# An expert-choice MoE stream: whole k-tiles per chunk, six gate and up banks, and 128-partition transposes

## The chip, the cores and the metric
One core of one Trainium2 chip runs the kernel. The metric is the device time of one launch in microseconds (us); the profile measures the span from the first to the last instruction of one execution. Lower is better.

## The reference
One step of a hybrid backbone on 640 tokens of width 1024 (512 latent, 128 context), all in fp32: a mixer (RG-LRU and retention heads, out projection), and then a mixture of 16 experts. Each expert takes its top 64 latent and top 16 context tokens:

```
cap = EC_CAPACITY_FACTOR * n // N_EXPERTS          # 64 latent, 16 context
probs = softmax(h @ router_w); gate, idx = top_k(swapaxes(probs, 1, 2), cap)
xs  = h[idx]                                       # 80 rows of 1024 per expert
hid = silu(xs @ wg) * (xs @ wu)                    # wg, wu: 1024 x 2048 per expert
ye  = (hid @ wd) * gate                            # wd: 2048 x 1024 per expert
out = zeros_like(h).at[idx].add(ye)
```

Gate, up and down of one expert are 8 MiB each, so the 16 experts read 384 MiB of weights once.

## The kernel before
The mixer, the router and the choice of tokens take the first 437 us. The rest is the expert stream, and the change is there.

**The chunks.** SyncE (SP) loads the expert weights in pieces of 1 MiB, 24 to an expert and 384 in all, into a ring of 18 buffers: 4 in the tensor `raw`, 10 in `late`, 4 in `arena`. Chunk number g can be issued once `x_used` shows that chunk g-18 has been multiplied. A gate or up chunk is half the columns (1024 of 2048) of two k-tiles of 128 rows: partition p reads two pieces of 4 KB that lie 1 MB apart, and the next partition's pieces lie 8 KB further. A down chunk gives partition p two neighbouring rows, 8 KB in one piece, and the next partition's lie 16 KB further (`expert_source`).

**The order.** `body_chunks` gives one expert's 24 chunks: the gate and up chunks of its second half of columns in pairs (8), down chunks of the first 1024 hidden rows (4), the next expert's first half of gate and up (8), the rest of down (4). All engines follow this order.

**TensorE (PE).** The 80 gathered rows stand turned in `xs_t`, 80 columns to a k-tile. A matmul takes 32 of these columns (16 for context) as stationary operand and streams 512 weight columns, and four of them fill the four column groups of 32 PSUM partitions. `gate_up` waits for both chunks of a pair and releases both behind the pair's last matmul; `down` takes one chunk. Both issue 12 matmuls for each chunk (288 for an expert, 4608 in all); fp32 makes two records of each. Gate and up of a half share banks 0 to 2 (3, 6 and 7 the first time), so PE must wait for `hid_rd` before the next half begins. Down sums in banks 4 and 5.

**The other engines.** ScalarE (`silu`) takes silu of the gate sums, VectorE (`hidden`) multiplies it by up and the router's weight, and `hid_turned` turns the product into `hidT` with 12 transposes of 32 partitions by 256, twice for an expert. VectorE also turns and modulates the next expert's gathered rows (`gathered`). GpSimd gathers the rows of an expert from `xn2_rows` and scatters its result into `f_rows` by indirect DMA. The first gather waits for the stores of `xn2_rows` and then for `slot_tok`, the list of tokens, which is picked out with small matmuls at L1105 to L1109.

The waits that hold PE in the stream, by line: L1132 is the first matmul of a gate and up pair, L1149 and L1154 are down.

Of the kernel before, what the change touches and what calls it, by code (L numbers as in the profile page):

```python
# [20 lines left out]
ALU = mybir.AluOpType  # L21
# [3 lines left out]
P = 128  # L25
# [35 lines left out]
PER_E = 24  # L61
N_BODY = N_EXP + 8
FIRST_BANKS = (3, 6, 7)
# [15 lines left out]
def build(nc, x_ctx, x_lat, vectors, state_ret, ada_w, ada_b, norm_mix_post, norm_ffn_post, w_in, lru_wa, lru_wi,  # L79
# [20 lines left out]
    gate = sb("gate", [P, 2])  # L100
# [28 lines left out]
    gates = region(18640, NEXP)  # L129
# [24 lines left out]
    v_b, pick = region(14688, NEXP), region(14720, NEXP)  # L154
# [7 lines left out]
    sgl = region(16384, 2, 512)  # L162
    hid = region(17408, 2, 512)
    hidT = region(7168, KT * SLOTS + 64)
# [60 lines left out]
    gate_rd, xs_m = sem("gate_column"), sem("gathered_scaled")  # L225
# [18 lines left out]
    def expert_source(e, kind, b, part):  # L244
# [8 lines left out]
    def body_chunks(last):  # L253

        def pair(b, nxt):

            return [(kind, b, part, nxt) for part in range(4) for kind in "gu"]

        def rows(b):

            return [("d", b, half, 0) for half in range(2)]

        if last:
            return pair(1, 0) + rows(0) + rows(1) + rows(2) + rows(3)
        return pair(1, 0) + rows(0) + rows(1) + pair(0, 1) + rows(2) + rows(3)

    FIRST_CHUNKS = [(kind, 0, part) for part in range(4) for kind in "gu"]
# [23 lines left out]
    def expert_chunk(n, e):  # L291

        return n - N_EXP + e * PER_E

    def load(sp_e, n, e, src):
        g = expert_chunk(n, e)
# [4 lines left out]
        sp_e.dma_start(ring[g % RING].rearrange("p (k n) -> p k n", n=D), src).then_inc(ring_in[g % RING], 16)  # L301
# [21 lines left out]
    def expert_landed(pe, n, e):  # L323

        g = expert_chunk(n, e)
        before = len(LANDING) // RAW if g % RING < RAW else 0
        pe.wait_ge(ring_in[g % RING], 16 * (before + g // RING + 1))
        return ring[g % RING].rearrange("p (k n) -> p k n", n=D)

    def turned(last, p, j):  # L330

        buf, at = (xs_t, 0) if last and p else (arena, 7168)
        return buf[:, at + j * SLOTS:at + (j + 1) * SLOTS]

    def expert_used(eng, n, e):

        eng.wait_ge(x_used, e * PER_E + (n - N_EXP + 1))

# [39 lines left out]
    def _(sync):  # L378
# [17 lines left out]
        def first_loads(some):  # L396
            for i in some:
                kind, b, part = FIRST_CHUNKS[i]
                load(sync, N_EXP + i, 0, expert_source(0, kind, b, part))

        def body_loads(e, some):
            for i in some:
                kind, b, part, nxt = body_chunks(e == LAST)[i]
                load(sync, N_BODY + i, e, expert_source(e + nxt, kind, b, part))

# [3 lines left out]
        first_loads(range(0, RAW))  # L409
        used(sync, N_EXP - 3)  # L410
        first_loads(range(RAW, RAW + 2))
        used(sync, N_EXP - 1)
        first_loads(range(RAW + 2, 8))
        body_loads(0, range(4))
# [5 lines left out]
        body_loads(0, range(4, LATE + RAW - 8))  # L420
# [6 lines left out]
        body_loads(0, range(LATE + RAW - 8, PER_E))  # L427
        for e in range(1, LAST):
            body_loads(e, range(PER_E))
        body_loads(LAST, range(PER_E - 8))  # L430

# [13 lines left out]
    def _(act):  # L445
# [274 lines left out]
        def silu(n, e, own, p, banks=(0, 1, 2)):  # L720

            expert_used(act, n, e)
            if not (isinstance(own, int) and own == 0 and p == 0):
                act.wait_ge(hid_rd, 4 * own + 2 * p)
            for b in range(2):
                nc.scalar.activation(sgl[64:128, b, :], psum[banks[b]][0:64, :], ACT.Silu).then_inc(sl_ev, 1)  # L726
                at = slice(32 * b, 32 * b + CAP_C)
                nc.scalar.activation(sgl[at, 0, :], psum[banks[2]][64 + 32 * b:64 + 32 * b + CAP_C, :], ACT.Silu).then_inc(sl_ev, 1)

        silu(N_EXP + 7, 0, 0, 0, FIRST_BANKS)  # L730

        def body(e, pr2, last):
            for i, (kind, b, part, nxt) in enumerate(body_chunks(last)):
                if kind == "u" and part == 3:
                    silu(N_BODY + i, e, e + nxt, b)
                if kind == "d" and b == 3 and part == 1:
                    expert_used(act, N_BODY + i, e)
                    if not isinstance(e, int) or e:
                        act.wait_ge(f_add, 16 * e)
                        act.wait_ge(ye_rd, 4 * e)  # L740
# [29 lines left out]
    def _(pe):  # L770
# [392 lines left out]
        def body(e, pr2, last):  # L1163
            for i, (kind, b, part, nxt) in enumerate(body_chunks(last)):
                n, own = N_BODY + i, e + nxt
                if kind == "g" and part == 0:
                    if nxt:
                        pe.wait_ge(xs_f, own)
# [683 lines left out]
```

## Time and profile before

| | us |
|---|---|
| three executions: median (lowest, highest) | 1478.9 (1472.89, 1480.43) |
| span of the profiled execution | 1472.7 |
| first matmul of the expert stream | 437.12 |
| last matmul of the expert stream ends | 1443.53 |
| PE waits for chunks in the stream | 10.2 |
| one expert on PE without waits | 61.80 |

The profile holds a span and no total for its own execution. The lowest of the three executions is 0.2 us above that span and the median 6.2 us, so the profiled execution's own time lies between 1472.9 and 1478.9 us as far as these figures tell. A PE that is busy in the profile need not be at its peak, since matmuls overlap; what the stream is worth is read from the time between like matmuls. The DMA share is the mean busy share of 16 DMA engines and can be slightly over 1.

### The profile page before, as it was taken

The page shows a single profiled execution, that of the slowest core. Times are in us where ns is not written, and L with a number is a line of the kernel's source. Part 1 is how long each engine was busy: PE and PEld are TensorE (multiplying, and loading weights), DVE is VectorE, ACT ScalarE, POOL GpSimd, SP SyncE. Part 2 cuts the span into 40 slices and gives each one's busy share as a digit, 9 for nine tenths or more (in the row PEclk, how much of TensorE's full clock was granted, in tenths as well). Part 3 has the DMA queues.
Part 4 walks back from the last instruction along what each step waited for, and adds up shares of the span by engine and source line. Part 5 has one row for each costly group of instructions (what it writes and reads, how often), then busy time and mean ns, then how long its engine had stood idle before and what let it go on. Part 6 is the DMA issues. An engine that isn't in the chain of part 4 may idle for free.

```text
span 1472.7 us, 25199 instructions
## 1 busy us (share of the span) xinstructions
PE 1365.7 (93%) x11028; PEld 591.2 (40%) x11028; DVE 670.5 (46%) x1235; ACT 278.1 (19%) x466; POOL 123.5 (8%) x76
## 2 busy tenths in 40 slices
PE   4899999979949999999999999999999999999992
PEld 3687776647823333333333333333333333333330
DVE  4546654442554353544535345353452534335344
ACT  5323454221510111011110101101010110101012
POOL 1222421211000000000000000000000000000000
PEclk9899999999959999999999999999999999999996
DMA  9521121676589999999999999999999999999984
GB/s 351 182 90 57 57 72 33 225 278 235 192 320 402 413 396 412 395 397 413 397 412 397 396 412 392 414 393 395 412 393 411 391 406 395 393 413 387 409 342 152
DMA packets 124275, 479.82 MB, mean 326 GB/s; under 512 B 11534, under 2 KB 13834, under 8 KB 107788
## 3 DMA queue, kind: packets, MB, share of 16 engines
q1 hardware_dynamic: 115234, 458.79, 79.3%
q0 software_dynamic: 3072, 10.49, 3.0%
q10 hardware_dynamic: 5866, 8.99, 2.0%
q8 instruction: 87, 1.43, 0.4%
q14 instruction: 16, 0.13, 0.0%
HBM read 464.59 MB, written 13.64 MB: 325 GB/s over the span
## 4 chain that ended last, share of the span: by engine, by line
PE 75%; DMA 10%; issue 6%; DVE 5%; ACT 2%; POOL 1%; SPq 0%; ACTq 0%; POOLq 0%; DVEq 0%
PE bank L1132 27%; PE bank L1137 14%; PE bank L1149 14%; PE bank L1154 7%; DMA late<-in_exp_up 3%; PE bank L369 3%; PE bank L371 3%; PE bank L370 3%; DMA raw<-in_w_out 2%; DMA arena<-in_exp_up 2%; DMA raw<-in_exp_up 2%; DMA raw<-in_ada_w 1%; PE bank L837 1%; PE bank L784 1%; PE bank L924 1%
## 5 line engine op out<-in xcount | busy, mean ns | idle before, releaser
L1132 PE MATMUL bank<-late,xs_t 128*32 128x512 f32 x1040 | 248.2, 594 | 7.2 <-DMA late<-in_exp_up 7.1
L1134 PE MATMUL bank<-late,xs_t 128*32 128x512 f32 x1040 | 246.0, 594 | 0.0
L1636 DVE SCALAR_TENSOR_TENSOR arena<-bank,gate,arena 64x512 f32<-64x512 f32 x64 | 73.3, 1145 | 288.0 <-ACT arena L726 286.0
L1588 DVE STREAM_TRANSPOSE arena<-arena 32x256 f32<-32x256 f32 x372 | 161.8, 435 | 71.9 <-PE bank L1154 66.1
L726 ACT ACTIVATE arena<-bank 64x512 f32<-64x512 f32 x64 | 37.7, 588 | 781.8 <-PE bank L1137 781.0
L1149 PE MATMUL bank<-late,arena 128*32 128x512 f32 x1280 | 153.0, 592 | 0.0
L1137 PE MATMUL bank<-late,xs_t 128*16 128x512 f32 x1040 | 137.8, 596 | 0.0
L1132 PEld LDWEIGHTS bank<-late,xs_t 128*32 128x32 f32 x1040 | 68.4, 110 | 161.3 <-issue 161.2
L1588 DVE STREAM_TRANSPOSE xs_t<-arena 32x256 f32<-32x256 f32 x192 | 83.5, 435 | 104.9 <-DMA arena<-xn_rows,slot_tok 102.1
L1132 PE MATMUL bank<-raw,xs_t 128*32 128x512 f32 x512 | 123.5, 599 | 3.1 <-DMA raw<-in_exp_up 2.2
L1134 PE MATMUL bank<-raw,xs_t 128*32 128x512 f32 x512 | 122.4, 600 | 0.0
L1132 PE MATMUL bank<-arena,xs_t 128*32 128x512 f32 x496 | 117.9, 592 | 0.9 <-DMA arena<-in_exp_up 0.9
L1134 PE MATMUL bank<-arena,xs_t 128*32 128x512 f32 x496 | 116.9, 592 | 0.0
L1770 POOL DMA_INDIRECT f_rows<-arena,slot_tok x16 | 22.8, 1426 | 970.7 <-ACT arena L745 970.7
L1154 PE MATMUL bank<-late,arena 128*16 128x512 f32 x640 | 84.3, 592 | 0.0
L1149 PEld LDWEIGHTS bank<-late,arena 128*32 128x32 f32 x1280 | 45.5, 110 | 92.8 <-issue 92.8
L369 PE MATMUL bank<-w_lo,act_hi 128*128 128x512 f32 x192 | 78.1, 407 | 1.8 <-DVE act_lo L1434 1.8
L370 PE MATMUL bank<-w_hi,act_lo 128*128 128x512 f32 x192 | 75.3, 392 | 0.0
L371 PE MATMUL bank<-w_hi,act_hi 128*128 128x512 f32 x192 | 75.2, 392 | 0.0
L1639 DVE SCALAR_TENSOR_TENSOR arena<-bank,gate,arena 16x512 f32<-16x512 f32 x64 | 72.2, 1128 | 0.9
L1137 PE MATMUL bank<-raw,xs_t 128*16 128x512 f32 x512 | 67.7, 594 | 0.0
L1674 DVE TENSOR_TENSOR arena<-bank,arena 16x512 f32<-16x512 f32 x32 | 21.9, 683 | 97.3 <-ACT arena L743 96.8
(257 smaller groups left out, 1739.5 us busy)
## 6 DMA issues: line engine op xcount, KB each, us to landing
late<-in_exp_down SPq DMA_DIRECT2D x82, 1024.0 KB, 19.7
late<-in_exp_gate SPq DMA_DIRECT2D x65, 1024.0 KB, 21.2
late<-in_exp_up SPq DMA_DIRECT2D x65, 1024.0 KB, 21.2
raw<-in_exp_gate SPq DMA_DIRECT2D x32, 1024.0 KB, 20.1
raw<-in_exp_up SPq DMA_DIRECT2D x32, 1024.0 KB, 19.1
arena<-in_exp_gate SPq DMA_DIRECT2D x31, 1024.0 KB, 20.7
arena<-in_exp_up SPq DMA_DIRECT2D x31, 1024.0 KB, 20.7
raw<-in_ada_w SPq DMA_DIRECT2D x24, 1024.0 KB, 8.5
```

The source lines that it names most:

```text
L369: nc.tensor.matmul(out, lh, rl, start=start, stop=False, **kw)
L370: nc.tensor.matmul(out, ll, rh, start=False, stop=False, **kw)
L371: return nc.tensor.matmul(out, lh, rh, start=False, stop=stop, **kw)
L726: nc.scalar.activation(sgl[64:128, b, :], psum[banks[b]][0:64, :], ACT.Silu).then_inc(sl_ev, 1)
L1132: mm(psum[banks[b]][32 * i:32 * i + 32, :], lat[i], g[:, j, c], start=first, stop=final)
L1134: mm(psum[banks[b]][64 + 32 * i:96 + 32 * i, :], lat[i], u[:, j, c], start=first, stop=final)
L1137: last = mm(psum[banks[2]][at + 32 * b:at + 32 * b + CAP_C, :], own, w[:, j, b * 512:(b + 1) * 512], start=first, stop=final)
L1149: mm(psum[4][64 * hf + 32 * i:64 * hf + 32 * i + 32, :], x[j][:, 32 * i:32 * i + 32], w[:, j, hf * 512:(hf + 1) * 512], start=first and j ...
L1154: ins = mm(psum[5][at:at + CAP_C, :], x[j][:, CAP_L:SLOTS], w[:, j, hf * 512:(hf + 1) * 512], start=first, stop=final)
L1588: last = nc.vector.transpose(dst[:, :, 0:32], src[s0:s0 + 32, :].rearrange("p (k f) -> p k f", k=KT)[:, :, q:q + 32])
L1636: stt(hid_out(0, CAP_L, b), rows4(psum[banks[b]][64:128, :]), gate[64:128, p:p + 1], rows4(sgl[64:128, b, :]), ALU.mult, ALU.mult)
L1639: stt(hid_out(CAP_L, SLOTS, b), rows4(psum[banks[2]][at, :]), gate[at, p:p + 1], rows4(sgl[at, 0, :]), ALU.mult, ALU.mult).then_inc(hid_rd, 1)
```

## The change
Each gate or up chunk becomes one whole k-tile (128 rows of all 2048 columns): partition p reads one row, 8 KB in one piece, the next partition's row right behind it. A down chunk still gives each partition 8 KB in one piece, but the partition's 16 rows stand together, so the next partition's piece lies 64 KB further. Gate of all columns sums in banks 0 to 2 and up in 3, 6 and 7; each bank holds one slot group of 32 rows by four blocks of 512 columns in its four quadrants. The third group takes 32 columns where 16 are context rows (the other 16 are not used).

The order becomes gate of e+1, down of e, up of e+1, each 8 chunks, and ends with gate 15, up 15, down 14, down 15. Each chunk is waited for and released alone, still with 12 matmuls. ScalarE writes silu straight to `hid`; VectorE multiplies three times over 128 partitions and turns three times with one transpose of 128 by 512. Gates are laid out three times over the partitions, so the choice of tokens has 17 small matmuls in place of 4 and two more small VectorE operations, and the `gate` copies and a memset of `hid` go. Gathers run two experts ahead. The loops of ScalarE and VectorE are written out.

```diff
+G_BANKS, U_BANKS, D_BANKS, LAST_D_BANKS = (0, 1, 2), (3, 6, 7), (4, 5), (0, 1)
...
+    one = lambda kind, e: [(kind, e, part) for part in range(8)]
+    order = one("g", 0) + one("u", 0)
+    for e in range(NEXP - 2):
+        order += one("g", e + 1) + one("d", e) + one("u", e + 1)
+    return order + one("g", NEXP - 1) + one("u", NEXP - 1) + one("d", NEXP - 2) + one("d", NEXP - 1)
...
-            w = exp_down[bass.ds(e, 1), b * 512:(b + 1) * 512, :].rearrange("o (p j) n -> p (o j) n", p=P)
-            return w[:, 2 * part:2 * part + 2, :]
-        w = {"g": exp_gate, "u": exp_up}[kind]
-        w = w[bass.ds(e, 1), :, b * D:(b + 1) * D].rearrange("o (k p) n -> p (o k) n", p=P)
-        return w[:, 2 * part:2 * part + 2, :]
+            return exp_down[e].rearrange("(p j) n -> p (j n)", p=P)[:, part * CH:(part + 1) * CH]
+        return {"g": exp_gate, "u": exp_up}[kind][e, part * P:(part + 1) * P, :]
...
+            expert_used(act, "g", e)
+            if e:
+                act.wait_ge(ht_rd, 3 * e)
+            for s in range(3):
+                nc.scalar.activation(hid[:, s, :].rearrange("s (j r) -> s j r", j=16), by_row(psum[G_BANKS[s]][:, :]),
+                                     ACT.Silu).then_inc(sl_ev, 1)
...
-        mm(psum[6][64:128, 0:NEXP], top_val[0:SLOTS, 64:128], ident[0:SLOTS, 0:NEXP], start=True, stop=True)
-        mm(psum[6][64:128, NEXP:2 * NEXP], top_val[0:48, 0:64], ident[0:48, 32:32 + NEXP], start=True, stop=True).then_inc(sl_ps, 1)
-        pe.wait_ge(sl_rd, 2)
-        mm(psum[6][0:48, 2 * NEXP:3 * NEXP], top_val[0:SLOTS, 0:48], ident[0:SLOTS, 64:64 + NEXP], start=True, stop=True).then_inc(sl_ps, 1)
+        for i in range(4):
+            for c, values, pick in ((0, 96, ident[0:SLOTS, 0:NEXP]), (NEXP, 64, own_rows),
+                                    (3 * NEXP, 32, ident[0:SLOTS, 32:32 + NEXP]), (4 * NEXP, 0, ident[0:SLOTS, 32:32 + NEXP])):
+                wide = 2 * NEXP if values == 64 else NEXP
+                last = mm(psum[6][32 * i:32 * i + 32, c:c + wide], top_val[0:SLOTS, values:values + 32], pick, start=True, stop=True)
+            if i % 2:
+                last.then_inc(sl_ps, 1)
...
+            if kind == "g" and e:
+                pe.wait_ge(xs_f, e)
+                pe.wait_ge(sl_ev, 3 * e)
+            if kind == "u" and e:
+                pe.wait_ge(hid_rd, 3 * e)
+            banks = G_BANKS if kind == "g" else U_BANKS
+            for k in range(KT):
...
+                w = expert_landed(pe, CHUNK_AT[kind, e, k])
+                for s in range(3):
...
+                    at = XS_AT[e % 2] + k * SLOTS + 32 * s
+                    for i in range(4):
+                        last = mm(psum[banks[s]][32 * i:32 * i + 32, :], xs_t[:, at:at + 32], w[:, i * 512:(i + 1) * 512],
+                                  start=(k == 0), stop=(k == KT - 1))
+                last.then_inc(x_used, 1)
...
+        def down(e):
...
+            pe.wait_ge(ht_rd, 3 * e + 3)
+            if e == LAST:
+                pe.wait_ge(sl_ev, 3 * NEXP)
+            elif e:
+                pe.wait_ge(ye_rd, 4 * e)
...
+                stt(h, by_row(psum[U_BANKS[s]][:, :]), gates[:, GATE_AT[s] + e:GATE_AT[s] + e + 1], h,
                     ALU.mult, ALU.mult).then_inc(hid_rd, 1)
+            for s in range(3):
+                dve.wait_ge(hid_rd, 3 * e + s + 1)
+                nc.vector.transpose((last_hidT if e == LAST else hidT)[s], hid[:, s, :]).then_inc(ht_rd, 1)
...
+        gathered(1)
+        for e in range(LAST - 1):
+            hidden(e)
+            gathered(e + 2)
+            result(e)
+        hidden(LAST - 1)
+        hidden(LAST)
+        result(LAST - 1)
+        result(LAST)
...
         gather_rows(0)
+        gather_rows(1)
         for e in range(NEXP):
-            if e < LAST:
-                gather_rows(e + 1)
+            if e + 2 < NEXP:
+                gather_rows(e + 2)
             scatter_rows(e)
```

## Rows read from the trace of the kernel before

**Rows 1.** The page: busy time, DMA share and GB/s in 40 slices
```profile
PE 1365.7 (93%) x11028; PEld 591.2 (40%) x11028; DVE 670.5 (46%) x1235; ACT 278.1 (19%) x466; POOL 123.5 (8%) x76
...
DMA  9521121676589999999999999999999999999984
GB/s 351 182 90 57 57 72 33 225 278 235 192 320 402 413 396 412 395 397 413 397 412 397 396 412 392 414 393 395 412 393 411 391 406 395 393 413 387 409 342 152
```

**Rows 2.** Windows; columns are stretch, length, each engine's busy us, PEclk, DMA share, GB/s
```profile
437.00:441.00 4.00, 3.88 (x20) 1.07 (x24) 1.10 (x6) 0.00 (x0) 0.68 (x1) 0.50 0.99 377
481.00:518.00 37.00, 37.00 (x348) 11.16 (x344) 14.38 (x21) 4.25 (x8) 0.00 (x0) 1.00 1.02 412
1340.00:1352.00 12.00, 9.07 (x72) 2.78 (x68) 3.74 (x9) 0.00 (x0) 0.53 (x1) 0.88 1.03 353
```

**Rows 3.** PE's waits from 437 to 1445 us: total us, times, longest
```profile
PE bank L1132 <- DMA late<-in_exp_up: 7.1, 4, 2.9
PE bank L1132 <- DMA raw<-in_exp_up: 2.2, 2, 2.1
PE bank L1132 <- DMA arena<-in_exp_up: 0.9, 1, 0.9
...
PE bank L1149 <- DVE xs_t L1588: 0.6, 1, 0.6
```

**Rows 4.** Chain of work that ended last: start us, us, what
```profile
634.96 1.72 PE bank L1149 x16
...
696.76 1.72 PE bank L1149 x16
...
1171.28 1.72 PE bank L1149 x16
...
1236.60 1.72 PE bank L1149 x16
```

**Rows 5.** DMA view, 458 to 462 us
```profile
DMA packets 427, 1.64 MB, mean 411 GB/s; under 512 B 26, under 2 KB 26, under 8 KB 427
```

**Rows 6.** DMA view, 478 to 482 us
```profile
DMA packets 234, 1.69 MB, mean 422 GB/s; under 512 B 28, under 2 KB 28, under 8 KB 28
```

**Rows 7.** DMA view, 1110 to 1170 us
```profile
DMA packets 5216, 24.02 MB, mean 400 GB/s; under 512 B 390, under 2 KB 390, under 8 KB 4187
...
q1 hardware_dynamic: 5019, 23.29, 97.2%
```

**Rows 8.** DMA view, 444 to 510 us: size, median us from issue to landing
```profile
late<-in_exp_gate SPq DMA_DIRECT2D x3, 1024.0 KB, 9.0
```

**Rows 9.** DMA view, 1420 to 1445 us, in 40 slices of 0.625 us
```profile
GB/s 419 433 419 419 433 393 419 354 236 210 210 210 210 210 210 210 210 223 210 210 210 210 184 131 79 13 0 0 0 0 0 0 0 0 0 0 0 0 0 0
```

**Rows 10.** Groups by line and form: busy us, mean ns, idle before
```profile
L1132 PE MATMUL bank<-late,xs_t 128*32 128x512 f32 x1040 | 248.2, 594 | 7.2 <-DMA late<-in_exp_up 7.1
...
L1588 DVE STREAM_TRANSPOSE arena<-arena 32x256 f32<-32x256 f32 x372 | 161.8, 435 | 71.9 <-PE bank L1154 66.1
...
L1154 PE MATMUL bank<-late,arena 128*16 128x512 f32 x640 | 84.3, 592 | 0.0
...
L1636 DVE SCALAR_TENSOR_TENSOR arena<-bank,gate,arena 64x512 f32<-64x512 f32 x64 | 73.3, 1145 | 288.0 <-ACT arena L726 286.0
```

**Rows 11.** Timeline, 425 to 437 us: start, us, instruction, idle before and releaser
```profile
425.36 0.39 PE L1107 MATMUL bank<-const,arena 48*64 48x16 f32 x2
...
425.69 0.34 PE L1109 MATMUL bank<-const,arena 80*48 80x16 f32 x2
...
425.96 6.11 PE L1000 MATMUL bank<-rows,const 128*128 128x512 f32 x8
...
427.87 0.94 POOL L1752 MEMSET arena<- 32x1024 f32 x1 [73.92 <-DMA xn_rows<-arena]
...
435.03 1.33 PE L1117 MATMUL bank<-const,arena 80*128 80x80 f32 x8 [2.97 <-DMA arena<-xn_rows,slot_tok]
```

**Rows 12.** DMA view, 8 to 28 us
```profile
DMA packets 4682, 7.59 MB, mean 379 GB/s; under 512 B 1189, under 2 KB 1189, under 8 KB 4682
```

More of the change, by code:

```diff
@@ L395, in _, with loads @@
                                 sync.dma_start(gw[i][at, :, kind, d, at], heads[:, 2 * i:2 * i + 2, :]).then_inc(gw_in, 16)
[L396 to L404, printed above, removed]
+        def loads(some):
+            for g in some:
+                load(sync, g)
         sync.wait_ge(fz, 1)
@@ L426, in _ @@
         sync.wait_ge(sl_ps, 2)
[L427 to L430, printed above, removed]
+        loads(range(LATE + RAW, len(CHUNKS)))
         sync.wait_ge(f_add, 16 * NEXP)
@@ L718, in _ @@
         nc.scalar.activation(sm[:, 0:80], sm[:, 0:80], ACT.Exp).then_inc(lg_exp, 1)
[L720 to L740, printed above, removed]
-                    for hf in range(2):
-                        at = slice(32 * hf, 32 * hf + CAP_C)
-                        nc.scalar.copy(sgl[at, 1, :], psum[5][64 + 32 * hf:64 + 32 * hf + CAP_C, :]).then_inc(yc_ev, 1)
-                    for hf in range(2):
-                        nc.scalar.copy(ye[0:CAP_L, hf * 512:(hf + 1) * 512], psum[4][64 * hf:64 * hf + 64, :]).then_inc(ye_rd, 1)
@@ L1158, in _ @@
-        pe.wait_ge(gr_ev, 8)
-        for part in range(4):
-            pe.wait_ge(x0_rd, part // 2 + 1)
-            gate_up(N_EXP + 2 * part, 0, part, xs[0], FIRST_BANKS)
[L1163 to L1168, printed above, removed]
-                    if e or nxt:
-                        pe.wait_ge(hid_rd, 4 * e + (2 + 2 * nxt))
-                if kind == "u":
-                    gate_up(n - 1, e, part, xs[1 - pr2 if nxt else pr2])
-                if kind == "d":
-                    if part == 0 and b % 2 == 0:
-                        pe.wait_ge(ht_rd, 2 * e + (b // 2 + 1))
-                    if b == 0 and part == 0 and (not isinstance(e, int) or e):
-                        pe.wait_ge(ye_rd, 4 * e)
-                    down(n, e, b, part, last)
@@ L1184, in _ @@
+        pe.wait_ge(gr_ev, 8)
+        gate_up("g", 0)
+        gate_up("u", 0)
+        for e in range(LAST - 1):
+            gate_up("g", e + 1)
+            down(e)
+            gate_up("u", e + 1)
+        gate_up("g", LAST)
+        gate_up("u", LAST)
+        down(LAST - 1)
+        down(LAST)
     @block.vector
@@ L1642, in first_gathered, with result @@
+        def result(e):
+            own = psum[(LAST_D_BANKS if e == LAST else D_BANKS)[1]]
+            for hf in range(2):
+                at = slice(32 * hf, 32 * hf + CAP_C)
+                dve.wait_ge(yc_ev, 2 * e + hf + 1)
+                tt(ye[CAP_L:SLOTS, hf * 512:(hf + 1) * 512], own[at, :], yc[at, :], ALU.add).then_inc(ye_rd, 1)
         def first_gathered():
```

222 lines of the change are left out of this document (81 added, 141 removed).

## The prediction, on record before the change was run

> **What bounds the kernel now.** I read the page first. Up to slice 11 no one thing is full; from slice 12 to 38 both PE and the DMA engines are, at 390 to 414 GB/s [rows 1]. So the stream has two floors that lie close together, and I worked out both.
>
> PE's floor: the chain has the same down matmul of successive experts at 634.96 and 696.76 us, 61.80 us apart [rows 4]. That is 24 chunks of 2.575 us, or 288 matmul calls of 214.6 ns. Late in the stream the same step takes 65.32 us (1171.28 to 1236.60) [rows 4], though the granted clock is full: something starves PE there. PE's waits name it: 10.2 us in seven waits for an up chunk, and 0.6 us for the last turned product [rows 3].
>
> The DMA floor: between 1110 and 1170 us SP's queue moved 23.29 MB, 0.388 MB/us [rows 7]. An expert is 25.17 MB, so it takes 64.8 us, 3.0 more than PE takes. This hides for long behind the ring. At 444 to 510 us a chunk lands 9.0 us after its issue, three to four chunks in flight, some 14 of 18 ahead of PE [rows 8]. 14 chunks are 36 us, and at 3.0 an expert they last 12 experts, up to about 1179 us; the late step above shows starvation by then. The DMA engines are full from the start (share 1.02) [rows 2]: they are the slower floor all along, and PE only finds it out at the end. What can be had is what PE waits, not the 3.0 us an expert.
>
> The ledger of PE: first to last matmul 1443.53 - 437.12 = 1006.4 us, 16 x 61.80 = 988.8, so 17.6 us are lost. 2.0 of these are the first 4 us at clock 0.50, 1.4 are 12 us at 0.88 behind the longest chunk wait [rows 2], 10.2 and 0.6 are the waits, and 3.4 have no name.
>
> **The change, part by part.**
>
> *PE work.* 12 matmuls a chunk and 288 an expert, as before, all with 512 columns. New is that the four column groups each stream other weights under one stationary operand, and that the third group has 32 columns in place of 16. The down matmuls of the context rows already stream four different weight slices, with 16 columns, and take 592 ns of record against 594 for the latent gate ones with 32 [rows 10]. The nearest bounds are these and 599 at worst in other buffers, under 1.2%. I take 0 and keep +12 us (988.8 x 1.2%) as an end.
>
> *DMA pieces.* In 458 to 462 us every packet was under 8 KB, gate and up alone, and 411 GB/s came; in 478 to 482 us nearly all were of 8 KB, a stretch of down, and 422 came [rows 5, 6]. A chunk of 1.0486 MB costs 2.551 or 2.485 us. The change turns 16 chunks an expert from the first kind into the second: 16 x 0.066 = 1.06 us less. The DMA floor becomes 64.8 - 1.06 = 63.7 us, still above 61.8, but the deficit is 1.9 an expert and not 3.0. Over the 14.8 experts up to the last wait that is 28 us, inside the ring's 36. PE is no longer starved, with some 8 us over. Half the gain would still give 14.8 x 2.47 = 36.6, the edge. Bounds: nothing (the whole difference is down's own pattern), to the full 1.06.
> At the end the DMA engines last moved data at about 1436 us, half the rate gone from 1426 on, so some engines lag [rows 9]. 15 x 1.06 = 16 us earlier is 1420, and PE, which will end near 1430, needs its last chunk at 1427. That cover holds too.
> The Trainium skill, page "DMA: Bandwidth & Descriptors", section "Specifications", has line rate from transfers of 512 B up, by which 4 and 8 KB would be alike; the two stretches above differ by 2.7%, so the trace doesn't agree. By that rule the time would be that of the rival "pieces bring nothing".
>
> *Chunks waited for and released one at a time.* A starved PE now waits for 1 MiB and not for a pair, and SP gets the buffer 2.575 us sooner. That is worth at most 2.6 us, once, and only while PE is starved. With the floor reached it adds nothing.
>
> *Down's wider step.* Each partition still reads 8 KB, but 64 KB apart. No row shows that step. The nearest with other pieces and steps is the prologue, pieces of 2 KB at most 24 KB apart: 379 GB/s [rows 12], 8 to 10% under the others, and part of that is its shorter pieces. The bounds are 0 and +0.28 us a chunk (2.77 against 2.485); I take 0, as the size of the piece alone explains the differences seen.
> The same page, section "Latency and other measured facts", speaks against wide steps: copies with rows 512 KiB apart ran at 207 GB/s against 214 in full, 2 MiB apart at 164. By that an estimate for 64 KiB would be a loss of at most 3%, 0.6 us an expert, which the margin above carries; no row here shows it.
>
> *Handoffs.* After up of e the product is 3 multiplies and 3 transposes. One multiply took 1145 ns, and a transpose of 32 partitions by 256 took 435 [rows 10]: 3.4 us, and 1.3 to 10.4 us for the transposes (between 3 and 24 such tiles), 5 to 14 us together. Gate of the next expert, 20.6 us on PE, lies between it and down. If it took over 20.6 us, down and silu would be late. Silu of e+1 has down's 20.6 us, banks are free an expert ahead, results of down have 41 us. Gathers run two ahead, so their rows are ready some 40 us before use. The last product is turned under down 14, so the 0.6 us wait at the end goes [rows 3]. Nothing is added.
>
> *Before the stream.* 13 more small matmuls, at a spacing of 0.27 to 0.33 us (L1107, L1109 and the start of L1000) [rows 11]: 3.5 to 4.3 us. Six of them are ahead of the list of tokens, but the gather waits for the stores of its rows until 427.87 and then for a memset to 428.8 [rows 11], which covers about 2 us. All 13 are ahead of the gate rows, which end at 432.07 and would end at 435.6 to 436.4; the turning of the first rows starts at 435.03 [rows 11]. So the stream starts 0.5 to 1.4 us later, and I take +0.8. Less idle there might spare part of the 2.0 us of half clock; I count 0.
>
> *Sum.* Gone: 10.2 + 0.6 waits, 1.4 clock, and 1.3 of the 3.4 without a name, as each restart loses a little beside its wait: 13.5. Added: 0.8. The stream ends near 1430.8, the 29.2 us behind it stay. The span is 1472.7 - 12.7 = 1460.0. What lies around the span was 0.2 us by the lowest of the three executions and 6.2 by the median; a floor set by PE should vary less than one set by transfers, so I take 3: **1463 us**, 1.1% under the median.
>
> **The rivals.**
> - *Pieces bring nothing.* For: the stretches of 8 KB are all down's, so the 2.7% could be its own. Against: both read every byte of the same kind of tensor at a full queue. The waits stay, less one chunk: 1472.7 - 2.6 + 0.8 = 1470.9, as a time 1471 to 1477. Chance 0.13.
> - *Down's 64 KB step slows it* (the slower side). The place is the 8 down chunks, the price up to 0.28 us each, 2.26 an expert: 64.8 - 1.06 + 2.26 = 66.0, 1.2 above before, times 15 is 18 us. The span would be 1472.7 + 18 - 2.6 + 0.8 = 1489, the time about 1492. It undoes the gain from +0.13 us a chunk (5%) and makes the kernel over 0.5% slower from +0.21 (8.5%). For: nothing measured here excludes it. Against: from 4 KB at 8 KB to 8 KB at 16 KB the rate rose. Chance 0.14.
> - *PE is the slower one now*: the new layout or a handoff costs each expert up to 1.2% of its 61.8 us. 1460 + 3 + 12 = 1475. For: the order is new. Against: equal rows. Chance 0.06.
> - *More than the ledger*: all 3.4 us without a name and the half clock go too, 1463 - 2.1 - 2.0 - 0.8 and the execution near its span: under 1456. Chance 0.05.
>
> **How the numbers follow.** The forecast has the remaining 0.62. Its own range is 1456 to 1468 (terms of 2 us either way, and 0.2 to 6.2 around the span). 0.5%, about what this kernel's measurement can tell from no change, is 7.4 us: faster is under 1471.5. The forecast, the low case and a part of the PE rival give faster 0.70; the rival without effect and most of the PE rival give 0.15; down's step gives slower 0.15. A range that leaves out down's step and a little at the low end is 1455 to 1478.
>
> **What would show it.** Right: no or nearly no PE wait for a chunk; down matmuls of successive experts 61.8 us apart to the end; all windows between gathers at 418 to 422 GB/s; the stream from about 438 to 1431. Wrong: stretches of down below 410 GB/s; steps of 64 us or more in the last third; waits on `ht_rd`, `xs_f` or `hid_rd`; like matmuls more than 214.6 ns apart with a full clock.

## The result, and the profile after

The changed kernel takes 1453.47 us (median of 4, 1449.55 to 1458.84) against 1479.16 us before: a ratio of 0.9846, 95% interval 0.9815 to 0.9877, so 1.5% faster. The forecast was 1463 (1.1% faster) and the range 1455 to 1478; the direction held and so did the mechanism in the stream, but the gain is 9.5 us larger, and the time lies 1.5 us below the low end of the range. It is the case "more than the ledger" (under 1456), which was given 0.05. The profiled execution took 1452.85 us with a span of 1451.0, so 1.9 us lie around a span, against the 3 that were taken. The 1479.16 is the median of four executions; the 1478.9 in the table of before is that of three of them.

The page of the changed kernel (parts 1 to 3). Against [rows 1] the DMA engines are as full, at 398 to 421 GB/s in slices 12 to 37 in place of 387 to 414, and the same 479.82 MB came in 91507 packets, 42252 of them under 8 KB. The last line is that of the kernel before, with 124275 packets:

```profile
PE 1357.1 (94%) x11054; PEld 633.9 (44%) x11054; DVE 416.0 (29%) x787; ACT 228.0 (16%) x386; POOL 123.8 (9%) x76
...
DMA  9521121675489999999999999999999999999984
GB/s 356 186 91 58 58 73 33 228 259 217 190 344 398 421 402 421 400 408 416 399 421 402 417 407 403 420 403 420 400 400 420 403 420 400 411 412 413 421 323 154
DMA packets 91507, 479.82 MB, mean 331 GB/s; under 512 B 11534, under 2 KB 13834, under 8 KB 42252
DMA packets 124275, 479.82 MB, mean 326 GB/s; under 512 B 11534, under 2 KB 13834, under 8 KB 107788
```

The chain of the changed kernel (start us, us, what). The up and gate blocks of successive experts stand 61.80 us apart (578.02, 639.82), and late in the stream too (1196.02, 1257.82), where before like blocks stood 65.32 apart [rows 4]:

```profile
578.02 41.20 PE bank L1112 x384
639.82 41.20 PE bank L1112 x384
...
1196.02 41.20 PE bank L1112 x384
1257.82 41.20 PE bank L1112 x384
```

PE's waits from 425 to 1425 us. No wait for a chunk is left of the seven of [rows 3]; the first line is the step from the turned rows to the stream's first matmul, the second the end of the first gather:

```profile
PE bank L1112 <- issue: 1.0, 1, 1.0
PE bank L1091 <- DMA arena<-xn_rows,slot_tok: 0.9, 1, 0.9
```

The DMA view from 1110 to 1170 us. SP's queue moved 23.83 MB, 0.397 MB/us, so an expert takes 63.4 us (64.8 before [rows 7]; 63.7 was forecast). That is still more than PE's 61.8. The last line is of the kernel before in the same stretch:

```profile
DMA packets 3472, 24.56 MB, mean 409 GB/s; under 512 B 398, under 2 KB 398, under 8 KB 558
...
q1 hardware_dynamic: 3275, 23.83, 96.6%
...
late<-in_exp_gate SPq DMA_DIRECT2D x4, 1024.0 KB, 29.4
...
late<-in_exp_gate SPq DMA_DIRECT2D x3, 1024.0 KB, 21.8
```

The time from issue to landing doesn't tell how much cover is left: here it is 29.4 us and PE never waits, before it was 21.8 us and PE waited. What tells is when a chunk lands against when PE reaches it. By the landings in the trace, and PE's start of chunk g at 433.61 + 2.5755 g, the chunks of the changed kernel land 29.6 us ahead of PE at chunk 48, 5.0 us at chunk 360, and 3.9 us at the least (chunk 350, landed at 1331.1, reached at 1335.0). That is 1.9 us less for each expert.

Windows at the start of the stream and late in it (stretch, length, PE, PEld, DVE, ACT, POOL busy us, PEclk, DMA share, GB/s). The stream starts at a granted clock of 1.00 (2.4 GHz), where before its first 4 us had 0.50 (1.2 GHz) [rows 2]:

```profile
433.60:437.60 4.00, 3.99 (x40) 1.55 (x44) 0.94 (x4) 0.00 (x0) 0.21 (x1) 1.00 0.98 411
1147.00:1184.00 37.00, 37.00 (x352) 13.51 (x347) 10.88 (x22) 1.57 (x3) 0.00 (x0) 1.00 1.01 415
```

The timeline ahead of the stream. The stores of the gathered rows have landed at 421.86 and the gather (L1696) now waits for the list of tokens. The 16 small matmuls (two records each, so x32) take 1.33 us together, the gate rows (L970) end at 430.89, before the gather does:

```profile
421.86 0.94 POOL L1689 MEMSET arena<- 32x1024 f32 x1 [68.86 <-DMA xn_rows<-arena]
...
424.42 1.33 PE L1081 MATMUL bank<-const,arena 80*32 80x16 f32 x32
...
425.68 5.21 PE L970 MATMUL bank<-rows,const 128*128 128x512 f32 x8
...
426.30 0.17 DVE L1542 CAST slot_tok<-bank 16x16 uint32<-16x16 f32 x1
...
427.34 1.08 POOL L1696 DMA_INDIRECT arena<-xn_rows,slot_tok  x1 [4.54 <-DVE slot_tok L1542]
...
431.83 0.77 PE L1091 MATMUL bank<-const,arena 80*128 80x80 f32 x8 [0.94 <-DMA arena<-xn_rows,slot_tok]
...
433.61 10.51 PE L1112 MATMUL bank<-raw,xs_t 128*32 128x512 f32 x96 [1.01 <-issue]
```

Groups by line and form: busy us, mean ns of one, idle before. A matmul still takes 592 ns of record, with 32 columns and with 16:

```profile
L1112 PE MATMUL bank<-late,xs_t 128*32 128x512 f32 x3312 | 359.8, 592 | 0.0
...
L1136 PE MATMUL bank<-late,arena 128*16 128x512 f32 x592 | 79.1, 592 | 0.0
...
L1581 DVE SCALAR_TENSOR_TENSOR arena<-bank,arena 128x512 f32<-128x512 f32 x48 | 33.1, 745 | 323.3 <-PE bank L1112 323.3
...
L1585 DVE STREAM_TRANSPOSE arena<-arena 128x512 f32<-128x512 f32 x46 | 29.0, 679 | 0.0
```

From here on each profile is split at three points: VectorE's first read of the logits (408.61 us before, 408.33 after), the first matmul of the stream, and the end of its last. The columns are the step from logits to stream, the length of the stream, what lies behind it, and PE's chunk waits. These four come from the one profiled execution of each kernel, so differences of a few tenths are not results. Each ratio is against the kernel before as run beside it (median 1477.86 us for e1 to e4, 1476.01 for e5 to e8, 1475.28 for e9 and e10, 1476.05 for e11 and e12), so kernels are compared by their ratios.

| kernel | median us | ratio, 95% interval | logits to stream | stream | behind | chunk waits |
|---|---|---|---|---|---|---|
| before | 1479.16 | 1 | 28.5 | 1006.4 | 29.2 | 10.2 |
| changed | 1453.47 | 0.9846 [0.9815, 0.9877] | 25.3 | 989.0 | 28.4 | 0 |
| e1 changed, 4 KB | 1469.77 | 0.9941 [0.9921, 0.9961] | 26.1 | 1000.9 | 29.1 | 9.3 |
| e2 before, 8 KB | 1457.43 | 0.9854 [0.9822, 0.9886] | 25.3 | 989.8 | 29.2 | 0 |
| e3 changed, down 16 KB apart | 1455.67 | 0.9849 [0.9815, 0.9883] | 25.9 | 989.0 | 29.2 | 0 |
| e4 changed, in pairs | 1454.09 | 0.9843 [0.9812, 0.9875] | 25.3 | 989.0 | 29.4 | 0 |
| e5 before, light | 1460.71 | 0.9900 [0.9862, 0.9937] | 27.3 | 991.4 | 28.9 | 0 |
| e6 before, fill | 1475.59 | 1.0004 [0.9986, 1.0021] | 27.8 | 1006.4 | 28.9 | 10.9 |
| e7 changed, 4 KB in first 12 | 1456.98 | 0.9876 [0.9841, 0.9912] | 26.2 | 989.0 | 29.0 | 0 |
| e8 changed, 4 KB in the rest | 1466.23 | 0.9942 [0.9922, 0.9962] | 25.4 | 1000.6 | 29.0 | 9.1 |
| e9 changed, 2 KB | 1500.35 | 1.0149 [1.0112, 1.0185] | 26.1 | 1032.4 | 29.1 | 25.2 |
| e10 changed, 4 KB in pairs | 1469.91 | 0.9962 [0.9942, 0.9982] | 25.9 | 1002.7 | 29.1 | 9.6 |
| e11 before, stores first | 1479.23 | 1.0007 [0.9980, 1.0033] | 29.5 | 1008.8 | 29.0 | 11.6 |
| e12 changed, stores first | 1456.36 | 0.9867 [0.9837, 0.9897] | 27.4 | 990.6 | 29.5 | 0 |

In the changed kernel the gain of 21.7 us of span is 17.4 in the stream, 3.2 between logits and stream, 0.8 behind it and 0.3 ahead of the logits.

### The profile page after: what moved, and what is told of

Same layout as the page of the kernel before. It is cut to its first block, busy times and chain, and to the rows that moved or that the text cites. A ratio compares the mean times of both kernels' runs of the same rounds, so it can differ in the third digit from the quotient of the medians.

```text
span 1451.0 us, 24230 instructions
## 1 busy us (share of the span) xinstructions
PE 1357.1 (94%) x11054; PEld 633.9 (44%) x11054; DVE 416.0 (29%) x787; ACT 228.0 (16%) x386; POOL 123.8 (9%) x76
## 2 busy tenths in 40 slices
DMA packets 91507, 479.82 MB, mean 331 GB/s; under 512 B 11534, under 2 KB 13834, under 8 KB 42252
## 4 chain that ended last, share of the span: by engine, by line
PE 86%; DVE 5%; DMA 4%; ACT 2%; POOL 1%; issue 1%; SPq 0%; ACTq 0%; POOLq 0%; DVEq 0%
PE bank L1112 45%; PE bank L1131 15%; PE bank L1136 8%; PE bank L355 4%; PE bank L356 4%; PE bank L357 4%; PE bank L754 1%; DMA raw<-in_ada_w 1%; DMA raw<-in_w_out 1%; PE bank L807 1%; PE bank L894 1%; POOL arena L1671 1%; POOL w_lo L300 1%; ACT w_hi L295 1%; PE bank L917 0%
## 5 line engine op out<-in xcount | busy, mean ns | idle before, releaser
L1112 PE MATMUL bank<-late,xs_t 128*32 128x512 f32 x3312 | 359.8, 592 | 0.0
L1112 PEld LDWEIGHTS bank<-late,xs_t 128*32 128x32 f32 x3312 | 130.4, 110 | 225.0 <-issue 225.0
L1112 PE MATMUL bank<-arena,xs_t 128*32 128x512 f32 x1440 | 157.7, 592 | 0.0
L1112 PE MATMUL bank<-raw,xs_t 128*32 128x512 f32 x1392 | 152.9, 592 | 1.0 <-issue 1.0
L702 ACT ACTIVATE arena<-bank 128x512 f32<-128x512 f32 x48 | 25.2, 598 | 626.3 <-PE bank L1112 626.3
L1707 POOL DMA_INDIRECT f_rows<-arena,slot_tok x16 | 22.8, 1425 | 939.5 <-ACT arena L715 880.0
L1112 PEld LDWEIGHTS bank<-arena,xs_t 128*32 128x32 f32 x1440 | 56.7, 110 | 97.9 <-issue 97.9
L1112 PEld LDWEIGHTS bank<-raw,xs_t 128*32 128x32 f32 x1392 | 54.7, 110 | 95.2 <-issue 95.2
L355 PE MATMUL bank<-act_lo,w_hi 128*128 128x512 f32 x128 | 53.6, 419 | 11.2 <-DVE act_lo L1226 11.2
L300 POOL TENSOR_TENSOR w_lo<-raw,w_hi 128x512 fp32r<-128x512 f32 x16 | 35.8, 2236 | 204.5 <-ACT w_hi L295 204.5
L356 PE MATMUL bank<-act_hi,w_lo 128*128 128x512 f32 x128 | 51.9, 405 | 0.0
L357 PE MATMUL bank<-act_hi,w_hi 128*128 128x512 f32 x128 | 51.4, 401 | 0.0
## 6 DMA issues: line engine op xcount, KB each, us to landing
late<-in_exp_gate SPq DMA_DIRECT2D x74, 1024.0 KB, 25.2
raw<-in_exp_up SPq DMA_DIRECT2D x34, 1024.0 KB, 26.1
```

Of the source, the lines that this page charges most:

```text
L300: ops.tensor_tensor(w_lo[:, n % WS, at], landed(n)[:, at], w_hi[:, n % WS, at], ALU.subtract).then_inc(done, 1)
L355: nc.tensor.matmul(out, lh, rl, start=start, stop=False, **kw)
L356: nc.tensor.matmul(out, ll, rh, start=False, stop=False, **kw)
L357: return nc.tensor.matmul(out, lh, rh, start=False, stop=stop, **kw)
L702: nc.scalar.activation(hid[:, s, :].rearrange("s (j r) -> s j r", j=16), by_row(psum[G_BANKS[s]][:, :]), ACT.Silu).then_inc(sl_ev, 1)
L1112: last = mm(psum[banks[s]][32 * i:32 * i + 32, :], xs_t[:, at:at + 32], w[:, i * 512:(i + 1) * 512], start=(k == 0), stop=(k == KT - 1))
```

## The experiments

Theory "pieces": a piece of 8 KB in place of two of 4 KB makes each gate and up transfer shorter, so that the ring never runs dry. Rival "chunking": the finer wait and release and the new order did it.

**e1: the changed kernel with pieces of 4 KB.**

```diff
-        return {"g": exp_gate, "u": exp_up}[kind][e, part * P:(part + 1) * P, :]
+        b, q = part // 4, part % 4
+        return {"g": exp_gate, "u": exp_up}[kind][e, :, b * D:(b + 1) * D].rearrange("(k p) n -> p k n", p=P)[:, 2 * q:2 * q + 2, :]
...
```

> The changed kernel, but each gate or up chunk is fetched as before the change: two pieces of 4 KB a partition, from two k-tiles and half the columns. The order, the matmuls, the single-chunk waits stay (the weights multiplied are then the wrong ones). Theory 'pieces': DMA moves about 408 GB/s between gathers in gate and up, the deficit per expert is back at 3 us, PE waits for chunks again 6 to 10 us in the last third, and the stores of the gathered rows land near 427 us and not 422, so the stream starts 1 to 2 us later: 1452 + 9 to 13 = 1461 to 1465 us. Rival 'chunking' (waiting and releasing one chunk at a time and the new order took the starvation away): no chunk wait of PE, 1451 to 1455 us.

Measured 1469.77 us, above the 1461 to 1465 of the theory, though the waits are inside its 6 to 10 us. PE waits for chunks again, 9.3 us in eight waits, all in the last third:

```profile
PE bank L1117 <- DMA late<-in_exp_up: 5.8, 4, 2.2
PE bank L1117 <- DMA raw<-in_exp_up: 2.1, 2, 1.4
PE bank L1117 <- DMA arena<-in_exp_gate: 0.8, 1, 0.8
PE bank L1117 <- DMA late<-in_exp_gate: 0.6, 1, 0.6
```

The rival "chunking" expected none. 1.0% of the 1.5% is back, so chunking is not the main part; but 0.6% stays without the pieces.

**e2: the kernel before with pieces of 8 KB.** The transfers alone are changed, the pairs and the order stay. PE then multiplies the wrong weights: a chunk now brings one k-tile of all columns where the old order takes two k-tiles of half the columns.

```diff
-        w = w[bass.ds(e, 1), :, b * D:(b + 1) * D].rearrange("o (k p) n -> p (o k) n", p=P)
-        return w[:, 2 * part:2 * part + 2, :]
+        kk = 4 * b + part
+        return w[e, kk * P:(kk + 1) * P, :]
...
```

> The kernel before, but each gate or up chunk is fetched as one whole k-tile, one piece of 8 KB a partition (the weights multiplied are then the wrong ones). Theory 'pieces': PE's chunk waits vanish, stream 991 to 994 us long, stores land near 422 us so the stream starts near 434 to 435; 14 to 18 us faster than before, 1461 to 1465 us. Rival 'chunking': waits of some 10 us stay, within 4 us of before.

Measured 1457.43 us, ratio 0.9854, inside the interval of the whole change, and below the 1461 to 1465 us of the theory. The only wait of PE left in the stream is the last turned product of [rows 3]:

```profile
PE bank L1150 <- DVE xs_t L1589: 0.6, 1, 0.6
```

The step from logits to stream is 25.3 us as in the changed kernel. So the transfers alone give the whole time. They don't give the right result in the old order: chunks of whole k-tiles can be multiplied as they come because gate and up of all columns have six banks and an order of their own, and that is what the rest of the change is for.

**e3: the changed kernel with down 16 KB apart.**

```diff
-            return exp_down[e].rearrange("(p j) n -> p (j n)", p=P)[:, part * CH:(part + 1) * CH]
+            b, half = part // 2, part % 2
+            return exp_down[e, b * 512:(b + 1) * 512, :].rearrange("(p j) n -> p (j n)", p=P)[:, half * CH:(half + 1) * CH]
```

The rows go to the wrong partitions.

> The changed kernel, but down chunks are fetched with the step of before, 16 KB from partition to partition and not 64 KB, same pieces of 8 KB (rows go to the wrong partitions). Theory 'pieces': the step does nothing, DMA at 420 GB/s in down stretches as in the changed kernel, time within 3 us of it (1450 to 1457). Rival 'step': down stretches rise by 3% or more to 430 GB/s, landing times shorter; the time stays since PE sets it.

Measured 1455.67 us. The DMA view from 1110 to 1170 us is that of the changed kernel (24.56 MB, 409 GB/s) within 0.01 MB:

```profile
DMA packets 3470, 24.57 MB, mean 409 GB/s; under 512 B 395, under 2 KB 395, under 8 KB 555
```

The step of 64 KB costs nothing that shows; the slower rival of the forecast falls.

**e4: the changed kernel in pairs.** Even k-tiles wait for two chunks, odd ones release two.

```diff
-                w = expert_landed(pe, CHUNK_AT[kind, e, k])
+                if k % 2 == 0:
+                    expert_landed(pe, CHUNK_AT[kind, e, k])
+                    expert_landed(pe, CHUNK_AT[kind, e, k + 1])
+                w = ring[CHUNK_AT[kind, e, k] % RING]
...
-                last.then_inc(x_used, 1)
+                if k % 2:
+                    last.then_inc(x_used, 2)
```

> The changed kernel, but gate and up chunks are waited for and released two at a time, as before the change. Theory 'pieces': PE isn't starved, so nothing is lost, 1450 to 1457 us and no chunk wait. Rival 'chunking': chunk waits of PE return and it is 5 us or more slower than the changed kernel.

Measured 1454.09 us, a stream of 989.0 us as in the changed kernel. Where PE isn't starved, the finer wait and release are worth nothing.

**e5: the kernel before with half of each down chunk.** The matmuls run on what the buffer holds.

```diff
-            return w[:, 2 * part:2 * part + 2, :]
+            return w[:, 2 * part:2 * part + 1, :]
...
-        sp_e.dma_start(ring[g % RING].rearrange("p (k n) -> p k n", n=D), src).then_inc(ring_in[g % RING], 16)
+        dst = ring[g % RING].rearrange("p (k n) -> p k n", n=D)[:, 0:src.shape[1], :]
+        sp_e.dma_start(dst, src).then_inc(ring_in[g % RING], 16)
```

> The kernel before with only the first 4 KB of each partition's 8 KB in every down chunk fetched (the other half is left out, the matmuls run on what the buffer holds), pieces of gate and up stay at 4 KB: 20 MiB an expert and not 24. It takes the starvation away without touching pieces, order or matmuls. Theory 'pieces': PE's chunk waits go, and with them all but the half clock at the start: stream 990 to 992 us long. Rival 'order' (the new order or the six banks save PE time of their own): the stream stays 3 us or more longer than the 989.0 of the changed kernel even with the clock full.

Measured: the stream is 991.4 us and has this one wait, the last product:

```profile
PE bank L1150 <- DVE xs_t L1589: 0.6, 1, 0.6
```

991.4 - 988.8 - 0.6 = 2.0. Of these some 1.6 are the low clock at its start (0.59 over 438.46 to 442.46 us), and 0.2 stand in the changed kernel too. So the 3.4 us of the forecast's ledger that had no name all but vanish with the starvation, and the old order and banks lose nothing else on PE: the rival "order" falls too.

**e6: the kernel before with 12 small matmuls in PE's idle time ahead of the stream.**

```diff
+        for i in range(12):
+            mm(psum[4][:, 0:16], ident, ident[:, 0:16], start=True, stop=True)
```

> The kernel before with 12 extra small matmuls (128x128 by 16 columns, result unused) between the gate rows and the turning of the first gathered rows, where PE stood idle. If the idle time there was why the first 4 us of the stream ran at clock 0.50, the clock stands at 1.00 from the stream's first matmul and the stream loses 2.0 us less; waits for chunks stay, since DMA sets the end, so the time moves by 2 us at most. If not, the first 4 us stay at 0.50.

Measured 1475.59 us, no change. Part of the idle time was filled, but the clock of the stream's first microseconds was still low. Windows of this kernel (the added matmuls, the turning, the stream's start):

```profile
431.00:434.00 3.00, 2.93 (x25) 2.65 (x23) 0.91 (x2) 0.00 (x0) 0.00 (x0) 1.00 0.39 152
434.00:436.40 2.40, 0.77 (x8) 0.62 (x8) 1.14 (x5) 0.00 (x0) 0.66 (x1) 0.94 0.29 32
436.40:440.00 3.60, 3.53 (x20) 1.01 (x24) 1.06 (x5) 0.00 (x0) 0.26 (x1) 0.57 0.95 353
```

PE was busy for 2.93 of the 3.00 us up to 434.0, but for only 0.77 of the 2.40 behind, so e6 neither shows nor rules out that idle time was the cause. What the profiles show is that the clock was full where the gate rows ended 2.0 to 3.2 us ahead of the stream (changed, e1 to e4, e7 to e10), and low where they ended 4.8 to 6.8 us ahead (before, e5, e6, e11, e12). In a starved stream the clock brings little: PE lost 0.4 us less to it here than before (0.62 against 0.51 over the first 4 us), and waited 0.7 us more for chunks.

**e7 and e8: 4 KB in the first 12 chunks only, and in all but these.** The edit is that of e1 under a condition, and as in e1 the weights that these chunks bring are the wrong ones.

```diff
+        if not (CHUNK_AT[kind, e, part] < 12):
+            return {"g": exp_gate, "u": exp_up}[kind][e, part * P:(part + 1) * P, :]
...
```

> The changed kernel with pieces of 4 KB in the first 12 chunks only, those issued ahead of the stores of the gathered rows. If shorter queue time of these chunks moved the start, the step from the logits to the stream grows from 25.3 us to 26 or more; the stream stays 989 to 990 us long, since the ring still covers it; 1451 to 1458 us in all.

> The changed kernel with pieces of 4 KB in gate and up chunks from the 13th on. Theory 'pieces': the stream is 999 to 1003 us long with 8 to 11 us of chunk waits in the last third, as with 4 KB everywhere, and the start stays 25.3 us behind the logits; 1465 to 1470 us.

Measured: e7 has the stream of the changed kernel (989.0) and a step of 26.2 us; e8 has the stream of e1 (1000.6, 9.1 us of waits) and the step of the changed kernel (25.4). So the pieces in the ring's later chunks give the stream. The 0.9 us more of e7's step are not a slower gather, which took 4.5 us as in the changed kernel (429.92 to 434.47). Its list of tokens was late: one small VectorE operation of the picking took 1.05 us beside a GpSimd memset. The first two lines are e7, the third is the same operation in the changed kernel:

```profile
425.34 1.05 DVE L1540 TENSOR_SCALAR arena<-arena 16x16 f32<-16x16 uint32 x1
425.42 0.94 POOL L1694 MEMSET arena<- 32x1024 f32 x1 [69.10 <-DMA xn_rows<-arena]
...
423.65 0.17 DVE L1535 TENSOR_SCALAR arena<-arena 16x16 f32<-16x16 uint32 x1
```

The memset starts when the stores have landed. That is 15.4 to 16.1 us behind the logits with 4 KB pieces ahead of them (e7, e10, e1), and 13.5 to 14.7 with 8 KB in a kernel with the same order of loads (changed, e3, e4, e8). The same meeting is in e3 (a copy of 0.93 us where others take 0.18) and in e9 (0.96 us). In these three the list is ready 18.7 to 18.9 us behind the logits, in all others 18.0. So the 4 KB pieces ahead of the stores did make them land later, but what a landing time costs hangs on what VectorE does just then, and e3 paid it with 8 KB.

**e9: pieces of 2 KB.**

```diff
+        b, q = part // 2, part % 2
+        return {"g": exp_gate, "u": exp_up}[kind][e, :, b * 512:(b + 1) * 512].rearrange("(k p) n -> p k n", p=P)[:, 4 * q:4 * q + 4, :]
...
```

> The changed kernel, but each gate or up chunk is fetched in four pieces of 2 KB a partition (four k-tiles, 512 columns; the weights multiplied are then the wrong ones). If each packet has a fixed cost, the 128 packets more a chunk that took it from 2.49 to 2.56 us tell the rest: 256 more packets a chunk are 0.13 us more, 2.68 us or 391 GB/s between gathers, 2.1 us an expert more than with 4 KB, and the stream becomes some 25 to 32 us longer than with 4 KB (1026 to 1033 us), the time 1490 to 1500 us. If 4 KB is already the point below which only size counts, as line rate from small pieces up would have it, 408 GB/s stay and the time is that with 4 KB, about 1468.

Measured 1500.35 us and a stream of 1032.4, both where a fixed cost for each packet put them (the time just past the end of its bracket). The DMA view of e9 from 700 to 704 us, only pieces of 2 KB:

```profile
DMA packets 773, 1.54 MB, mean 386 GB/s; under 512 B 19, under 2 KB 19, under 8 KB 773
```

Over all windows of 4 us without a gather that hold one kind alone, the rate is 420.5 GB/s with 8 KB (close to two hundred windows of the changed kernel), 408.0 with 4 KB (some ninety of e1) and 385.5 with 2 KB (some hundred of e9). A chunk of 1.0486 MB thus takes 2.494, 2.570 and 2.720 us. 128 packets more cost 0.076 us, 256 more 0.150. Each of the 16 engines carries 8 and 16 more, so it is 9.5 and 9.4 ns a packet. A change of 0.3 GB/s in a rate moves these by some 0.2 ns and more, so they say about 9 to 10 ns and not that the two are equal to the tenth.

**e10: the changed kernel with 4 KB, in pairs.** The edits of e1 and e4 together, with the wrong weights of e1.

> The changed kernel with pieces of 4 KB and gate and up chunks waited for and released two at a time. With 4 KB alone the stream was 1000.9 us, 5.5 less than before the change. If the single-chunk wait and release is what gives these 5.5, the stream is 1004 to 1007 us here and the time 3 to 6 us above the 4 KB one; if the new order gives them, it stays at 1000 to 1002.

Measured 1469.91 us, stream 1002.7, 1.8 us over e1:

```profile
PE bank L1120 <- DMA raw<-in_exp_up: 4.5, 3, 2.1
PE bank L1120 <- DMA late<-in_exp_up: 3.1, 3, 1.6
PE bank L1120 <- DMA arena<-in_exp_up: 1.4, 1, 1.4
PE bank L1120 <- DMA late<-in_exp_gate: 0.6, 1, 0.6
```

The stream is between the two expectations. But 1.7 of the 1.8 us are one low clock behind a wait: e10 waited 2.1 us, until 1288.8, and then ran 4 us at 0.57, which loses 0.43 x 4 (first line), while e1 waited 2.2 us, until 1220.7, and kept the full clock (second line):

```profile
1289.00:1293.00 4.00, 4.00 (x24) 1.24 (x20) 0.00 (x0) 0.00 (x0) 0.00 (x0) 0.57 1.03 410
1220.70:1224.70 4.00, 4.00 (x40) 1.21 (x44) 0.00 (x0) 0.00 (x0) 0.00 (x0) 1.00 1.03 410
```

The waits differ by 0.3 us (9.6 and 9.3) and the medians by 0.1. So it is not shown that waiting for single chunks is worth anything, even where PE is starved.

From the logits to the end of the stream it is 1028.6 us in e10, 1027.0 in e1 and 1034.9 before. Of the 6.3 us between e10 and before, 2.6 are the step from logits to stream. In the stream, the clock of 0.50 at its start [rows 2] is 2.0 that e10 doesn't have, the last turning 0.6 and the chunk waits another 0.6; a low clock behind one wait is in both. The other 0.5 stay open, and so does which part of the order or the banks brings this.

**e11 and e12: the stores of the gathered rows ahead of six chunks.** In both kernels (shown for the changed one):

```diff
+        for t in range(TILES):
+            sync.wait_ge(xn2_rd, t + 1)
+            sync.dma_start(xn2_rows[t * P:(t + 1) * P, :], xn2[:, t, :]).then_inc(xn2_out, 16)
         used(sync, N_EXP - 1)
         loads(range(RAW + 2, 12))
-        for t in range(TILES):
-            sync.wait_ge(xn2_rd, t + 1)
-            sync.dma_start(xn2_rows[t * P:(t + 1) * P, :], xn2[:, t, :]).then_inc(xn2_out, 16)
```

> The kernel before with the six expert chunks that stood ahead of the five stores of the gathered rows issued behind them. If the stores set the start of the stream there because they queue behind those chunks, they land 8 us or more sooner, the gather waits for the list of tokens, and the step from logits to stream falls from 27.3 to 28.5 us to about 25.5. The end of the stream is set by transfers, so the time moves by less than 3 us. If something else sets the start, the step stays.

> The changed kernel with the same move. Its gather waits for the list of tokens and not for the stores, so the step from logits to stream stays near 25.3 us, or falls by up to 1 us if the gather's own transfer finds a shorter queue; the six chunks land later but the ring covers it: 1450 to 1457 us. If the ring doesn't cover it, chunk waits appear.

Measured: neither kernel starts its stream sooner. The stores are early now, but the step is 29.5 us in e11, where 25.5 was expected if the stores set the start, and 27.4 in e12, where 25.3 or less was. The timeline of e12 shows where the time went:

```profile
407.75 0.94 POOL L1689 MEMSET arena<- 32x1024 f32 x1 [54.83 <-DMA xn_rows<-arena]
...
424.59 0.17 DVE L1542 CAST slot_tok<-bank 16x16 uint32<-16x16 f32 x1
...
425.63 1.08 POOL L1696 DMA_INDIRECT arena<-xn_rows,slot_tok  x1 [16.94 <-DVE slot_tok L1542]
...
432.27 0.77 PE L1091 MATMUL bank<-const,arena 80*128 80x80 f32 x8 [3.12 <-DMA arena<-xn_rows,slot_tok]
```

The rows are in memory 18 us before the gather is issued (425.63), but its own transfer now takes until 432.27, 6.6 us, against 4.5 in the changed kernel (427.34 to 431.83): it shares the engines with the chunks that were put behind. SP's queue moved this while the gather ran, in the changed kernel, before and in e12:

```profile
q1 hardware_dynamic: 21, 0.11, 6.1%
q1 hardware_dynamic: 168, 0.64, 26.6%
q1 hardware_dynamic: 197, 1.35, 48.5%
```

The gather took 4.5, 5.9 and 6.6 us. The theory that the queue position of the stores alone sets the start fell. In the kernel before, the gather was issued only once the stores and the memset behind them were done:

```profile
426.60 0.17 DVE L1576 CAST slot_tok<-bank 16x16 uint32<-16x16 f32 x1
...
429.10 1.08 POOL L1759 DMA_INDIRECT arena<-xn_rows,slot_tok  x1 [0.29 <-POOL arena L1752]
```

The list of tokens is ready 18.0 us behind the logits in both kernels (426.60 and 426.30). The gather is issued 20.5 us behind them before and 19.0 in the changed kernel, 1.5 us sooner; it takes 1.4 us less; and the turning takes 0.3 us less, at the full clock. That is the 3.2 us, and e2 has them with the pieces alone.

## Why the prediction was right in kind and short in size

- *What bounds the kernel, and that only PE's waits can be had*: held in the main. All waits went, the DMA floor still lies above PE's (63.4 against 61.8 us an expert), and the ring covers the difference. But the cover was thinner than worked out: 36 us of chunks ahead of PE were counted and 8 left over, the trace has some 30 and 3.9. The deficit of 1.9 us an expert was right.
- *Pieces*: 1.06 us an expert were forecast, the measured rates give 16 x 0.076 = 1.22, and the floors 1.4. By the rule of the Trainium skill (page "DMA: Bandwidth & Descriptors", section "Specifications": line rate from 512 B up) 4 and 8 KB would be alike. e9 and e1 differ by 2% in time between 2 and 4 KB, so in this kernel the measurement decides against it; the same page's "Why small descriptors are slow" names a fixed overhead for each packet, which goes with the near equal 9.5 and 9.4 ns here, though what it is made of no run here shows.
- *Down's wider step*: 0 was taken, and e3 shows 0. 24.56 MB came in 60 us with it, 24.57 with 16 KB.
- *PE work and handoffs*: held. Like blocks stand 61.80 us apart, and the three multiplies and the three transposes take 745 and 679 ns each, 4.3 us together, just under the 5 to 14 that were bracketed.
- **The step that failed is "Before the stream"**: +0.8 us was forecast and -3.2 measured from the logits on. Two things were mis-sized. The 13 added small matmuls were priced at 0.27 to 0.33 us each from the three of before, which had up to 64 columns; the 16 now take 1.33 us together, 0.083 each. The list of tokens is no later, and the gate rows end 22.6 us behind the logits against 23.5 before. And the effect of shorter transfers on the gather and its stores was left at nothing, though the stores' landing was in [rows 11] as the gather's releaser: e2 shows those 3.2 us with the pieces alone, 1.5 by an earlier gather and 1.4 by a shorter one. This step is 4.0 of the 9.0 us of span that the forecast (1460.0) missed.
- *The ledger*: 13.5 of 17.6 us were counted as gone, and 17.4 went. The 2.0 of half clock were counted as staying and the 3.4 without a name as mostly staying (2.1). e5 shows that the latter belong to the starvation nearly whole: with the 1.4 of low clock, starving cost some 15 us, of which the waits' own 10.2 are two thirds. So "more than the ledger", priced at 2.1 + 2.0 + 0.8 below the forecast and held to be rare, is what happened in the stream. This is 3.9 of the 9.0; the end behind the stream gave 0.8, and 0.3 lie ahead of the logits.
- *"A floor set by PE should vary less"* was wrong: the changed kernel's executions lie 9.3 us apart, those of before 7.5 and in the runs beside the experiments 13.0. The profiles put much of it ahead of the stream: the logits are read between 406.6 and 414.2 us in kernels of 1451 to 1482 us with the same work up to there (419.3 in e9).
- The rivals "pieces bring nothing" (e1, e2, e9), "down's step" (e3) and "PE is the slower one" (e5) all fell.

The new order, the six banks and the finer waits add no time gain that can be measured on top of the pieces (e2 0.9854 against 0.9846); they are what makes chunks of whole k-tiles give the right result. They are worth 0.6% where PE still starves (e1), 0.4% with pairs (e10), and these two intervals overlap. No version run here beats the changed kernel; e2, e3 and e4 are equal to it within their intervals.

## What to carry to other kernels

Where two floors lie within a few per cent and a deep ring stands between them, work out the deficit per period and the depth of the ring: that tells when the slower floor is felt, and a small gain in it can remove all of the waiting. Read the cover from when a buffer lands against when it is used, not from the time between issue and landing. Look first at the shape of the transfers: here they gave the whole gain in time, and the order and banks had to follow so that the result stays right. What lies ahead of such a stream feels the same transfers, so price every transfer that the first work waits for, not only the stream's own.

## What the runs showed of the hardware that was not expected

- Loads from 8 down to 2 KB a piece ran at 420.5, 408.0 and 385.5 GB/s (changed, e1, e9), as a fixed 9 to 10 ns for each packet on each engine would have it.
- Small matmuls of 32 stationary columns spread over the four column groups took 0.083 us each (16 in 1.33 us, at clock 0.50), against some 0.33 us one after another for those with 48 to 64 columns [rows 11].
- VectorE's multiply out of PSUM took 745 ns for 128 partitions by 512 with a stride of 16, against 1145 for 64 partitions by 512 with a stride of 4 [rows 10]; no run here separates the stride from the rest. One transpose of 128 by 512 took 679 ns, against 435 for 32 by 256.
- Small VectorE operations of 0.17 to 0.18 us took 0.93 to 1.05 us when a GpSimd memset of 0.94 us ran beside them (e3, e7, e9).
- The first microseconds of the stream ran at clock 0.57 in e6, though PE was busy for 3.70 of the 5.40 us ahead of it. A chunk wait of 2.1 us was followed by 4 us at 0.57 (e10), one of 2.2 us by the full clock (e1). What decides it stays open.
